# Second layer norm: variance from squares of uncentred x, summed in spread form; first RMS factor from the norm's own output

## What was changed

The variance of the second norm is taken as the sum of squares of x as it is, less the square of the sum over D. ScalarE squares x into `h_t` right after each update; GpSimd folds the eight blocks to four; TensorE sums these with ones as the stationary operand, so that the sum is spread over the partitions; VectorE combines the two sums; the root and the reciprocal are taken of 128 by 256 values, into `stat`. The centring stays, in between. Six products without use (`keep_clock(6)`) follow the sums on TensorE. The gain-bias product, the weighted squares and the bias sum are gone. GpSimd multiplies x by the factor while the tokens are made; ScalarE then forms squares of the norm's output (gain as scale, bias as bias), GpSimd and VectorE fold them as in the later norms, and TensorE sums them inside chunk 2 (bank 6, which chunk 3 waits for). Slot parts are therefore prepared in another order in the first feed-forward: those of chunk 3 and of chunk 4 come before and in iteration 0, none on VectorE in iteration 1. `second_norm_made` stays where it was, without a wait. Shortened diff:

```diff
@@ gpsimd
+            for i in range(2):
+                pool.wait_ge(S("raw_squared"), 2 * i + 2)
+                a, b = h_t[:, 4 * i:4 * i + 2, :], h_t[:, 4 * i + 2:4 * i + 4, :]
+                pool.tensor_tensor(a, a, b, ALU.add).then_inc(S("folded"), 1)
             pool.wait_ge(S("x_updates"), 2 * PAIRS)
             pool.dma_start(three["late"], late_in).then_inc(S("late_loaded"), 16)
+            for p in range(PAIRS):
+                pool.wait_ge(S("scaled"), 2 * p + 2)
+                pair = x_t[:, 2 * p:2 * p + 2, :]
+                by = stat[:, 2:3, :].to_broadcast([P, 2, T])
+                pool.tensor_tensor(pair, pair, by, ALU.mult).then_inc(S("x_by_pool"), 1)
             for layer in range(LAYERS):
-                if layer:
-                    squares_folded(3 * layer + 1)
+                squares_folded(3 * layer + 1)
@@ tensor, second_norm_sums
-                for p in range(PAIRS):
-                    pe.wait_ge(S("centred"), p + 1)
-                    for k in (2 * p, 2 * p + 1):
-                        pe.matmul(half(5, 0), gain_bias[:, k:k + 1].to_broadcast([P, P]), x_t[:, k, :],
-                                  start=k == 0, stop=k == KB - 1)
-                keep_clock(1)
                 for i in range(2):
                     pe.wait_ge(S("folded"), 2 + i)
...
+                    for k in (4 * i, 4 * i + 1):
+                        last = pe.matmul(half(1, 0), ones, h_t[:, k, :], start=k == 0, stop=k == 5)
                 last.then_inc(S("sum_ready"), 1)
...
-                weighted_squares(range(2))
-                spread_factor(1, 2)
-                weighted_squares(range(2, KB))
-                pe.matmul(ps[6][:, 0:1], ones, bias_sum, start=True, stop=True).then_inc(S("sum_ready"), 1)
+                keep_clock(6)
@@ tensor, gate_up
-                        if value > 1 and c == 1 and side == 1 and k == 0:
+                        if c == (2 if value == 1 else 1) and side == 1 and k == 0:
                             norm_sum(value)
@@ scalar, swiglu
                 if not at:
                     hi_b(at)
                     hi_b(at + 1)
+                    for p in range(PAIRS):
+                        second_norm_squares(p)
                 hi_a(at + 2)
...
+                if not at:
+                    hi_parts(at, 4)
+                norm_root(value, ACT.Silu)
                 for c in range(CHUNKS):
...
                     act.activation(sg, sg, ACT.Silu).then_inc(S("silu_done"), 1)
+                    if not at and c == 0:
+                        continue
                     if c + 4 < CHUNKS:
                         hi_parts(at, c + 4)
@@ scalar
+            def second_norm_squares(p):
+                act.wait_ge(S("x_by_pool"), 2 + p)
+                for k in (2 * p, 2 * p + 1):
+                    m = act.activation(sq[:, k, :], x_t[:, k, :], ACT.Square, scale=param("ln2_g", k),
+                                       bias=param("ln2_b", k))
+                m.then_inc(S("sq_ready"), 1)
...
             hi_a(0)
+            for p in range(PAIRS):
+                pair = slice(2 * p, 2 * p + 2)
+                act.wait_ge(S("x_updates"), PAIRS + p + 1)
+                act.activation(h_t[:, pair, :], x_t[:, pair, :], ACT.Square).then_inc(S("raw_squared"), 1)
+            table_for_root()
             hi_a(1)
...
+            act.wait_ge(S("var_ready"), 3)
+            act.activation(stat[:, 0, :], stat[:, 1, :], ACT.Sqrt, bias=eps_col, scale=1.0 / D)\
+                .then_inc(S("std_ready"), 1)
@@ vector, second_norm
+                lo_a(0)
+                dve.wait_ge(S("raw_squared"), PAIRS)
                 dve.wait_ge(S("sum_ready"), 3)
...
+                sums = ps[0][:, 0:T]
+                own(ts(stat[:, 0, :], sums, -1.0 / D, None, ALU.mult))
+                own.mark(tt(stat[:, 1, :], sums, stat[:, 0, :], ALU.mult))
...
+                centre(0)
+                centre(1)
                 dve.wait_ge(S("sum_ready"), 4)
...
+                tt(stat[:, 1, :], stat[:, 1, :], half_of(1), ALU.add).then_inc(S("var_ready"), 1)
+                centre(2)
+                centre(3)
                 dve.wait_ge(S("std_ready"), 3)
...
+                own(dve.reciprocal(stat[:, 2, :], stat[:, 0, :]))
                 for k in range(KB):
-                    stt(h_t[:, k, :], x_t[:, k, :], gain_first[:, k:k + 1], ps[1][:, T:2 * T], ALU.mult, ALU.mult)\
+                    stt(h_t[:, k, :], x_t[:, k, :], gain_first[:, k:k + 1], stat[:, 2, :], ALU.mult, ALU.mult)\
                         .then_inc(S("scaled"), 1)
                     if k >= 2:
                         tokens_lo(1, k - 2)
...
                 lo_b(0)
+                lo_a(1)
@@ vector, swiglu
+                if not at:
+                    lo_b(1)
+                squares_summed(value)
+                if f:
+                    lo_b(at + 1)
+                if not at:
+                    lo_parts(at, 3)
+                own(rms_factor(value))
                 for c in range(CHUNKS):
...
-                    if c + 3 < CHUNKS:
+                    if not at and c < 2:
+                        if c == 0:
+                            lo_parts(at, 4)
+                    elif c + 3 < CHUNKS:
                         lo_parts(at, c + 3)
...
-                    if not at and j == 0:
-                        for pair in range(PAIRS):
-                            residual_scaled(pair)
```

More of the change, by code:

```diff
@@ L231, in program @@
         negb = negb_tile[:, 0:4]
-        norm_cols = sb("norm_cols", [P, 4 * KB + 2])
-        gain_squared, gain_bias, gain_first, bias_squared = (norm_cols[:, KB * i:KB * (i + 1)] for i in range(4))
-        bias_sum, bias_mean = norm_cols[:, 4 * KB:4 * KB + 1], norm_cols[:, 4 * KB + 1:4 * KB + 2]
+        gain_first = sb("gain_first", [P, KB])[:, :]
         lams = sb("lams", [P, 8])
@@ L2126, in second_norm, with centre @@
             def second_norm():
-                dve.wait_ge(S("x_updates"), 2 * PAIRS)
-                lo_a(0, slice(0, D))
+                lo_a(0)
+                dve.wait_ge(S("raw_squared"), PAIRS)
                 dve.wait_ge(S("sum_ready"), 3)
-                for p in range(PAIRS):
+                sums = ps[0][:, 0:T]
+                own(ts(stat[:, 0, :], sums, -1.0 / D, None, ALU.mult))
+                own.mark(tt(stat[:, 1, :], sums, stat[:, 0, :], ALU.mult))
+                def centre(p):
                     pair = x_t[:, 2 * p:2 * p + 2, :]
[L2133 to L2137, removed]
-                lo_a(0, slice(D, PART_A * P))
+                    own.mark(stt(pair, over(sums, 2), -1.0 / D, pair, ALU.mult, ALU.add))
+                centre(0)
+                centre(1)
                 dve.wait_ge(S("sum_ready"), 4)
-                ts(r_tok[:], ps[1][:, 0:TT], 1.0 / D, EPS, ALU.mult, ALU.add).then_inc(S("var_ready"), 1)
+                own.wait()
+                tt(stat[:, 1, :], stat[:, 1, :], half_of(1), ALU.add).then_inc(S("var_ready"), 1)
+                centre(2)
+                centre(3)
                 dve.wait_ge(S("std_ready"), 3)
-                dve.reciprocal(r_tok[:], r_tok[:]).then_inc(S("factor_ready"), 1)
-                lo_a(1)
-                dve.wait_ge(S("factor_spread"), 3)
+                own.wait()
+                own(dve.reciprocal(stat[:, 2, :], stat[:, 0, :]))
                 for k in range(KB):
-                    stt(h_t[:, k, :], x_t[:, k, :], gain_first[:, k:k + 1], ps[1][:, T:2 * T], ALU.mult, ALU.mult)\
+                    stt(h_t[:, k, :], x_t[:, k, :], gain_first[:, k:k + 1], stat[:, 2, :], ALU.mult, ALU.mult)\
                         .then_inc(S("scaled"), 1)
@@ L2149, in second_norm @@
                         tokens_lo(1, k - 2)
-                own.mark(dve.tensor_copy(stat[:, 2, :], ps[1][:, T:2 * T]))
                 tokens_lo(1, KB - 2)
@@ L2153, in second_norm @@
                 lo_b(0)
-            def first_factor():
-                dve.wait_ge(S("sum_ready"), 5)
-                own(ts(bias_mean, ps[6][:, 0:1], 1.0 / D, EPS, ALU.mult, ALU.add))
-                own(tt(stat[:, 1, :], stat[:, 2, :], half_of(4), ALU.mult))
-                own(stt(stat[:, 1, :], half_of(5), 2.0, stat[:, 1, :], ALU.mult, ALU.add))
-                tt(stat[:, 1, :], stat[:, 1, :], stat[:, 2, :], ALU.mult).then_inc(S("var_ready"), 1)
-                lo_b(1)
-                dve.wait_ge(S("std_ready"), 4)
-                own(dve.reciprocal(stat[:, 3, :], stat[:, 0, :]))
-            def residual_scaled(p):
-                pair = x_t[:, 2 * p:2 * p + 2, :]
-                tt(pair, pair, over(stat[:, 2, :], 2), ALU.mult).then_inc(S("scaled"), 1)
+                lo_a(1)
             dve.wait_ge(S("x_loaded"), 16)
```

46 lines of the change are left out of this document (7 added, 39 removed).

## What the kernel has to compute

```python
def layer_norm(x, g, b):
    mu = jnp.mean(xf, axis=-1, keepdims=True)
    xc = xf - mu
    var = jnp.mean(xc * xc, axis=-1, keepdims=True)
    return xc * lax.rsqrt(var + NORM_EPS) * g + b
...
        ffn = hier_moe(x, w_group[l], b_group[l], w_expert[l], b_expert[l], w_gate_up[l], w_down[l])
        x = layer_norm(DN_ALPHA * x + ffn, ln2_g[l], ln2_b[l])
...
def _rmsnorm(x, gain):
    y = x32 * lax.rsqrt(jnp.mean(x32 * x32, axis=-1, keepdims=True) + NORM_EPS)
    return y * gain
def _swiglu(h, w_gate_up, w_down):
    g, u = jnp.split(h @ w_gate_up, 2, axis=-1)
    return (jax.nn.silu(g) * u) @ w_down
...
    for layer in range(DEPTH_2):
        x = x + 0.5 * _swiglu(_rmsnorm(x, ffn1_norm[layer]), ...)
        x = x + _hybrid_mixer(_rmsnorm(x, mix_norm[layer]), ...)
        x = x + 0.5 * _swiglu(_rmsnorm(x, ffn2_norm[layer]), ...)
```

## Where the time went without the edit

| what | value |
|---|---|
| time, median of 3 runs | 1667.19 us (1663.36 to 1667.35) |
| time of the profiled execution | 1663.21 us |
| its span, first to last instruction | 1661.4 us |
| PE busy | 1535.6 us (92%) |
| DVE busy | 976.0 us (59%) |
| ACT busy | 679.4 us (41%) |
| POOL busy | 360.4 us (22%) |

### Profiler output for the unedited kernel

The page is one execution under the profiler, slowest core; times in us unless marked ns, Lnnn a source line. Parts: engine busy times, 40 slices in busy tenths (PEclk is TensorE's granted clock), DMA queues, the critical chain, the costliest instruction groups (busy, mean ns, idle before and its releaser), DMA issues.

```text
span 1661.4 us, 30342 instructions
## 1 busy us (share of the span) xinstructions
PE 1535.6 (92%) x12384; PEld 1277.7 (77%) x12385; DVE 976.0 (59%) x1572; ACT 679.4 (41%) x985; POOL 360.4 (22%) x218
## 2 busy tenths in 40 slices
PE   9999987777777777999999999999999999999998
PEld 8889964444444434888889998888888899988887
DVE  5875731111111111888758678866788658788853
ACT  6464421111110001555635755544455436655542
POOL 1120040000000000154203614430344107324410
PEclk9999998888988889999999999999999999999999
DMA  8545689999999999654545455455554446465450
GB/s 352 198 174 207 243 362 428 433 433 432 433 434 431 433 435 427 257 191 171 179 158 178 160 222 190 175 178 210 190 189 167 178 156 197 152 223 190 169 179 26
DMA packets 37284, 421.05 MB, mean 253 GB/s; under 512 B 4330, under 2 KB 6522, under 8 KB 9154
## 3 DMA queue, kind: packets, MB, share of 16 engines
q1 hardware_dynamic: 36514, 415.49, 64.2%
q0 software_dynamic: 672, 4.15, 0.6%
HBM read 416.45 MB, written 3.18 MB: 253 GB/s over the span
## 4 chain that ended last, share of the span: by engine, by line
PE 82%; DMA 10%; DVE 3%; issue 2%; ACT 1%; ACTq 1%; SPq 0%; DVEq 0%
PE bank L1260 19%; PE bank L1277 10%; PE bank L1262 10%; PE bank L771 7%; PE bank L773 6%; PE bank L772 6%; PE bank L1150 6%; PE bank L1279 5%; DMA ring<-moe_w_dram 4%; DMA area<-moe_w_dram 4%; PE bank L1177 3%; PE bank L1085 2%; DMA ring<-first_w_dram 1%; PE bank L1360 1%; PE bank L1373 1%
## 5 line engine op out<-in xcount | busy, mean ns | idle before, releaser
L1260 PE MATMUL bank<-h_split,w_hi 128*128 128x512 f32 x1408 | 489.7, 392 | 0.6 <-DVE h_split L2087 0.6
L1260 PEld LDWEIGHTS bank<-h_split,w_hi 128*128 128x128 f32 x1408 | 264.3, 188 | 59.6 <-DVE h_split L2087 1.2
L1739 ACT CAST w_hi<-ring 128x2048 fp32r<-128x2048 f32 (+2 forms) x124 | 232.8, 1879 | 147.0 <-PE bank L1279 102.7
L678 POOL TENSOR_TENSOR area<-area,stat 128x256 f32<-128x256 f32 x88 | 215.4, 2447 | 293.9 <-DVE area L2578 293.9
L1262 PE MATMUL bank<-h_split,lo_last 128*128 128x256 f32 x840 | 234.8, 280 | 0.0
L2096 DVE TENSOR_TENSOR lo_last<-ring,w_hi 128x2048 fp32r<-128x2048 f32 (+3 forms) x75 | 174.2, 2325 | 7.2 <-ACT w_hi L1739 7.1
L1262 PE MATMUL bank<-h_split,lo_first 128*128 128x256 f32 x568 | 158.8, 280 | 0.0
L1262 PEld LDWEIGHTS bank<-h_split,lo_last 128*128 128x128 f32 x840 | 157.7, 188 | 0.0
L1150 PE MATMUL bank<-ring,sq 128*32 128x256 f32 x1408 | 111.8, 483 | 38.9 <-DVE sq L2501 33.0
L2507 DVE TENSOR_TENSOR sq<-sq,bank 128x128 f32<-128x128 f32 x32 | 9.2, 288 | 204.0 <-ACT sq L1706 204.0
L1150 PEld LDWEIGHTS bank<-ring,sq 128*32 128x32 f32 x1408 | 65.3, 137 | 79.8 <-issue 69.2
(11 more groups left out here) (481 smaller groups left out, 3406.5 us busy)
## 6 DMA issues: line engine op xcount, KB each, us to landing
ring<-moe_w_dram SPq DMA_DIRECT2D x38, 3072.0 KB, 29.8
ring<-layer_w_dram SPq DMA_DIRECT2D x56, 1536.0 KB, 6.6
area<-moe_w_dram SPq DMA_DIRECT2D x18, 3072.0 KB, 30.6
ring<-layer_w_dram SPq DMA_DIRECT2D x32, 1408.0 KB, 6.3
ring<-layer_w_dram SPq DMA_DIRECT2D x34, 1024.0 KB, 5.2
ring<-first_w_dram SPq DMA_DIRECT2D x21, 1536.0 KB, 6.7
ring<-moe_w_dram SPq DMA_DIRECT2D x12, 1536.0 KB, 11.9
area<-moe_w_dram SPq DMA_DIRECT2D x4, 1536.0 KB, 10.0
```

The lines of the kernel that those rows point to most:

```text
L678: pool.tensor_tensor(up, up, stat[:, 3, :], ALU.mult).then_inc(S("up_scaled"), 1)
L1260: pe.matmul(halves(first_bank + side), hi_of(q)[:, cols], h_split[:, :, k, :], start=k == 0, stop=False, skip_group_check=True)
L1739: act.copy(hi_of(q)[:, cols], ring[:, PLACES[q % len(PLACES)], cols]).then_inc(S("hi_a_ready"), 1)
```

## On the chip

New time over old: 1.0014, so close to no change.

The changed kernel takes 1669.8 us (median of 20 runs, 1666.8 to 1673.2), the kernel before 1667.4 (20 runs, 1663.4 to 1671.6): ratio 1.0014, interval 1.0007 to 1.0020. That is 2.4 us slower, within 0.3%. 1672.4 was forecast, with 1665.5 to 1677.0 as the range; "slower by more than 0.3%" had 0.50, "within 0.3%" 0.46.

What follows compares the result with a forecast made beforehand. TensorE, busy 835.96 of 839.00 us from 816 us, was taken as the bound. First start -0.47, tokens +3.22, chunk 1 +0.15, added product +0.47, chunk 5 +1.8 gave +5.2 on 1667.19: 1672.4 us, range 1665.5 to 1677.0.

Steps and rivals of the forecast that it cites:

- added product (chunk 2), wait for its squares: TensorE in chunk 2: new sum of squares adds 0.47 us; its squares are ready 1.35 us early, so no wait.
- wait before chunk 5: First feed-forward: slot 3's low part ready at 716.5, wanted by TensorE at 714.75, a stall of 1.8 us.
- chunk 6: Start of the first feed-forward's seventh chunk (c6) on TensorE: forecast 5.2 us later.
- Squares and factor: Ahead of the first feed-forward: squares, folds, root and reciprocal put the first scale at 680.25 against 681.14, 0.9 us won.
- Token chain: VectorE's scales and low parts beside GpSimd's four scalings: 1.03 us each; chunk 0 ends 2.75 us later.
- rival (b): Token chain: GpSimd's scalings do not hold it up; +2.2 us at c6; chance 0.20.
- (a): Token chain: GpSimd is passed over through VectorE's whole chain, its sum comes late; +6.2 us at c6; chance 0.15.
- Clock: TensorE idle 3.6 us before chunk 0: 3.4 us at 1.2 GHz, taken as costing nothing; other end +2.3 us.
- rival (d): TensorE's clock is low through chunk 0 and part of chunk 1: +7 to +10 us; chance 0.13.
- 0.15 us into chunk 1: TensorE entering chunk 1: waits 0.15 us for a low part made behind the token chain.
- after which the loop runs as before: From chunk 6 on, TensorE is fully busy: lateness or gain in front stays, and later moves cost nothing.
- my likeliest case: Whole kernel: the +5.2 us forecast, chance 0.48; slower by more than 0.3% (5.0 us) had 0.50.

Runs made afterwards that it cites:

- after_again: The changed kernel run once more, unaltered: ratio 1.0008 to the kernel before; first sum of x to chunk 6 took 52.37 us.
- thin: Changed kernel with GpSimd's four residual scalings on 2 columns a block in place of 256: ratio 0.9984 to the kernel before; sums to chunk 6 50.78 us.
- clock14: Changed kernel with fourteen clock-keeping products in place of six: ratio 1.0011 to the kernel before; sums to chunk 6 52.38 us.
- thin_clock: Changed kernel with GpSimd's scalings on 2 columns and twelve clock-keeping products: ratio 0.9988 to the kernel before; sums to chunk 6 49.19 us.
- cast: Changed kernel with slot 3's second part prepared one iteration earlier: ratio 1.0012 to the kernel before; sums to chunk 6 51.91 us.
- after_padded: Changed kernel with gain_first given 34 columns, so later tiles lie at the old addresses: ratio 1.0030 to the kernel before; chunk 6 to end 944.0 us.
- before_moved: Kernel before with only its later tiles moved 128 bytes lower, as in the changed kernel: ratio 0.9985 to the kernel before; chunk 6 to end 940.9 us.

## Afterwards

### Why the prediction was right and where it was not

The change itself went as the working has it, counted from the start of the sums of x:

| step | forecast | measured |
|---|---|---|
| first scale | 11.1 | 10.57 |
| first product of chunk 0 | 13.85 | 13.39 |
| long token steps | four, +1.03 each | four, +1.02 each |
| added product (chunk 2), wait for its squares | 0.47, none | 0.43, none |
| chunk 3 | 34.4 | 33.9 |
| wait before chunk 5 | 1.8 | 1.55 (1.71 from start to start) |
| chunk 6 | 53.0 (+5.2) | 52.33 (+4.5) |

*Squares and factor.* Forecast 0.5 us too late, because both folds and VectorE's weight step overlapped otherwise than set down: the fold came first and the low part paid (3.06 us in place of 2.28, at 676.75), and the two folds took 4.55 together. TensorE waited 1.31 us for the second fold, and VectorE's add came at 7.06 us after the start of the sums of x in place of 7.52; from there to the first scale it took 3.5 us, 3.6 in the forecast.

*Token chain.* Right in kind and size; the forecast gaps of about 1 us in chunk 0 stand in after_again (0.86, 0.85, 0.48) and are filled by slow products in the first trace. thin shows that GpSimd causes it; rival (b) is out, and (a) too, since GpSimd was served at each next boundary.

*Clock.* I took nothing, because the low level would fall where TensorE has time. clock14 shows just that. But the low stretch is longer than the 3.4 us of the earlier trace rows: windows of the changed kernel show 0.70, 0.50, 0.50, 0.60 from 686 to 694, and it would have cost 1.6 us (thin against thin_clock) had tokens been in time. By the forecast's own signs a clock under 0.9 past 687 meant rival (d); counted from the sums of x, the low level ended at 687.6 in the first trace, so the sign came, without the +7 us that went with it. In after_again it did not come, and the middle was the same: that sign could not tell the two apart. That nothing was lost to the clock is shown, but how long the low level lasts, about 6.8 us by the windows or not at all after one and the same wait, was not foreseen.

*Chunk 5.* Right, 0.25 too large. The 0.15 us into chunk 1 did not come (5.65 us in both kernels). I put the wait down to ScalarE's copy behind the cast, one term of a loop that is late as a whole: cast moved it to chunk 6.

*The rest.* Here a step failed: "after which the loop runs as before", TensorE's busy stretch passing on each delay and nothing else. It does pass the delay on; yet its pace on unchanged products moved by 3.0 us (0.3%) through a shift of 128 bytes. A line that the shortened diff leaves out brings it (`gain_first`, 8 columns, in the place of `norm_cols`, 34), and I took it for bookkeeping. Another 0.5 us is the clock of the last four products. Without the shift (after_padded) the change costs 5.0 us, interval 3.0 to 7.2, and the forecast was 5.2; an interval that wide bears it out, but not to the tenth, and by the traces it is 4.1. With it 4.5 - 3.5 = 1.0 us is left by the traces, 2.4 (1.2 to 3.3) by the 20 runs and 1.3 (none to 2.7) by the 12 of after_again. So the time stayed within 0.3%, where my likeliest case had it just outside. The forecast of 1672.4 is 2.6 us over the measured median because of that term, which the sum did not have; the stated range holds the time with the shift (1669.8) and without it (1672.5).

### What to carry to other kernels

When GpSimd is given work beside a chain of VectorE steps that read SBUF twice, price it as time added to the chain (here 1.02 us for 128x512). Two of the four long steps were low parts, which read SBUF twice in the kernel before as well, so the factor's move from PSUM to SBUF is not needed for it; GpSimd's work beside a factor in PSUM was not run. Where TensorE is busy to the end, a change of a tile's width in front of its operands is a change of its own: compare with a run that only moves tiles, in both directions, before a fraction of a percent is put down to the edit. And two costs that cover each other (late tokens, low clock) show little when they are removed one at a time: 1.6 us and nothing here, 3.2 together.

### What the runs showed of the hardware

TensorE's pace on the same products depends on where tiles lie in SBUF. With the tokens' tiles, and all others behind the changed one, at 160, 32, 64 and 0 bytes past a multiple of 512 (128, 0, 32 and -32 against the changed kernel) the rest took 944.4, 940.9, 948.3 and 952.6 us; up to the last down product 934.5, 931.5, 938.6 and 943.2. Repeats of one kernel agree to 0.1 us there, and so do the kernel before and the changed one at equal addresses (934.5 and 934.6; 931.5 and 931.5). Not all stages follow alike: the gate-up of layer 0's second feed-forward took 123.1, 123.1, 125.4 and 123.1 us, its mixer, to the start of that gate-up, 114.0, 113.5, 112.9 and 115.0. What in the address matters was not found; it is not plain alignment. Which tile matters was not found either: tiles in front of the changed one did not move, yet products with hid_probs, one of these, ran at 0.236 us in before and 0.230 in after_again from start to start. So the pair of operands, or the engines that write beside, may matter too; that was not tried.

The granted clock after a wait is not the same in each execution: after TensorE's wait of 3.79 us it stood at 0.50 in the windows from 688 to 692 in the first trace of the changed kernel, and at 1.00 all the way in after_again and after_padded. The last four products of the final norm took 1.22 us in both traces of the kernel before and 0.71 in before_moved.

A GpSimd step of 128x512 that reads SBUF beside VectorE steps with two inputs from SBUF made one of them take 1.49 to 1.50 us in place of 0.47, three times, and a group of three 1.03 us longer the fourth time; on 2 columns a block it made none longer (0.48).
